# The triangular inverse of a chunked scan: 32-blocks multiplied in 32x32 tiles on TensorE's diagonal, the last level in 64x64 tiles

## The chip, the cores and the metric

The kernel runs on the 8 NeuronCores of one Trainium2 chip, one program on all of them. Each core computes 128 of the 1024 tokens of the output. No core waits for another. The metric is the device time of the slowest core in microseconds (us). All data are float32.

## The reference, cut to what matters

One layer of a hybrid encoder. One projection of the normalised input feeds three groups of heads (RWKV-7 in both directions, 2-D neighbourhood attention with 4 heads, latent attention with 8 heads); their outputs are joined, projected, normalised and put through a SwiGLU FFN. The part that the change touches is the RWKV-7 scan:

```python
def step(S, inp):
    r_t, w_t, k_t, v_t, a_t, b_t = inp
    sa = jnp.einsum('bhvk,bhk->bhv', S, a_t)
    S_new = S * w_t[:, :, None, :] + sa[..., None] * b_t[:, :, None, :] + v_t[..., None] * k_t[:, :, None, :]
    y = jnp.einsum('bhvk,bhk->bhv', S_new if inclusive else S, r_t)
    return S_new, y
```

It has 4 heads of 64 channels and runs over 1024 tokens, once forwards and once backwards.

## The kernel before

**Chunks.** The scan is done in chunks of 128 tokens. A core needs nine chunk computations g = 0 to 8: seven others (0 to 6), whose effect on the state is passed on, and its own chunk in both directions (7 and 8). In a chunk the recurrence becomes a triangular system: for each of the four heads a strictly triangular 128x128 matrix (the tile NT) has to be inverted. TensorE (PE) multiplies, VectorE (DVE) and ScalarE (ACT) take the results out of PSUM, GpSimd (POOL) masks.

**The inverse.** It is built from blocks. The first step takes the 8x8 blocks on the diagonal (mask BLOCK) and inverts them with three products P2, P4, P8. Then come levels of doubling, 3 (8 to 16), 4 (16 to 32), 5 (32 to 64) and 6 (64 to 128), each a pair of products G and D (at level 6 G6 and DT6). Up to level 5 everything lies inside 32x32 or 64x64 blocks of the diagonal. The results are kept compact: XC, RS, NC and GC hold for each partition and head only the 32 columns of its own block. The left operands are full 128x128 matrices per head: LV holds NT times the mask of a level, and XT the transposed blocks spread on the diagonal over zeros. A product of four heads is written by `each`: per head one 128x128 left operand against the compact columns of all four heads together, 128 columns wide. Of what comes out only each head's own 32 columns are used (`own_columns`).

**Work between two products.** After P2, P4, P8, D3 and D4, DVE adds or copies the PSUM result (L1065 to L1070) and `spread_blocks` (L1127) transposes the four 32-row parts into the diagonal blocks of XT, four instructions. After G3, G4, G5 and G6 ACT copies (L752, L750). After D5 there are three or four small DVE copies and two transposes (L1076 to L1083). At NC, POOL masks NT with BLOCK, `compact` (L1120) transposes the four blocks, and DVE adds the unit blocks (L1035). POOL also masks the levels: LV3 behind NC, LV4 after P2, LV5 after G3, LV6 after G4, each 128x512 (L551), and clears XT once per chunk (L561).

**Order.** From 193 us on, four lists of jobs are merged into one `plan` before the program is built: the chunks with even g, the chunks with odd g, the passing on of the state (Z), and the attention heads (S, E, PT, PV, OT, WV and others). Each engine goes through the plan in this order and takes its own part of each job. The planner keeps a clock for each of PE, ACT and DVE with the costs of a table WEIGHTS (us of PE, ACT, DVE per kind of job), and takes next the job that could start first on PE, attention 0.05 us less urgent. The jobs of a chunk are

```python
[("NK0", g), ("NK1", g), ("AB", g), ("KV", g), ("NC", g), ("P2", g), ("P4", g)] + [("KAV", g)] * (not own) +
[("P8", g), ("G3", g), ("D3", g), ("G4", g)] + [("RR0", g)] * own + [("D4", g), ("G5", g)] + [("RR1", g)] * own +
[("D5", g), ("G6", g), ("DT6", g)] + ([("KAV", g), ("U", g), ("Y", g)] if own else [("W", g)] + [("M", g)] * (g > 0) + [("N", g)])
```

Results of scan jobs go in turn to the PSUM banks 5, 6 and 7. Two chunks are in work at once, one of each list, in two sets of buffers. Behind the stage the heads' outputs and the scan's are projected (L1539, L1555), normalised, and the FFN follows (L1599, L1585); its first weights (w_gate) are asked for behind the last head.

Lines of PE used below: L1417 is `each`; L1425 the products NK and RR; L1440 the transposes AB and KV; L1472 KAV; L1485 M; L1496 N; L1502 Z; L1329, L1341, L1354 the scores, the transposes and the values of attention. Each float32 product shows as two records of LDWEIGHTS and two of MATMUL.

## Time and profile before

| what | value |
|---|---|
| median of 3 runs | 609.93 us (609.12 to 611.61) |
| the profiled execution's own time | 611.15 us |
| its span on the slowest core | 609.6 us (cores: 604.3 to 609.6) |
| PE, DVE, ACT, POOL busy | 531.5, 306.4, 149.3, 81.0 us |
| mean granted TensorE clock of that core | 0.967 |

The profiled execution is one run with the hardware profiler; all durations come from its slowest core, core 1. A group of rows gives an engine's busy time and how often an operation ran. PE is TensorE's products, PEld its weight loads, which run beside the products. The ends of products are modelled, and they are pipelined: two in a row start closer together than one lasts. "Idle before" is the time an engine stood still ahead of an instruction, with the instruction that ended the wait.

### The profile page before, as it was taken

The page shows a single profiled execution, that of the slowest core. Times are in us where ns is not written, and L with a number is a line of the kernel's source. Part 1 is how long each engine was busy: PE and PEld are TensorE (multiplying, and loading weights), DVE is VectorE, ACT ScalarE, POOL GpSimd, SP SyncE. Part 2 cuts the span into 40 slices and gives each one's busy share as a digit, 9 for nine tenths or more (in the row PEclk, how much of TensorE's full clock was granted, in tenths as well). Part 3 has the DMA queues.
Part 4 walks back from the last instruction along what each step waited for, and adds up shares of the span by engine and source line. Part 5 has one row for each costly group of instructions (what it writes and reads, how often), then busy time and mean ns, then how long its engine had stood idle before and what let it go on. Part 6 is the DMA issues. An engine that isn't in the chain of part 4 may idle for free.

```text
span 609.6 us, 8904 instructions; the slowest of 8 cores (604.3 to 609.6 us)
## 1 busy us (share of the span) xinstructions
PE 531.5 (87%) x2966; PEld 388.6 (64%) x2966; DVE 306.4 (50%) x781; ACT 149.3 (24%) x342; POOL 81.0 (13%) x81
## 2 busy tenths in 40 slices
PE   0689999989997889879799988978988699999994
PEld 0588666658785778767677877857874244444461
DVE  5724332299796776655676785598433500000003
ACT  2721322232441412223332321321121110000001
POOL 1000000010151620240212330231000000000000
PEclk9879999999997999999999999999998799999999
DMA  7929411114104000052000000000207999999700
GB/s 243 323 71 282 154 36 35 34 52 139 37 1 160 31 2 1 1 152 109 1 2 1 2 2 2 1 1 2 91 15 240 314 329 311 333 316 325 243 1 34
DMA packets 25739, 67.49 MB, mean 111 GB/s; under 512 B 1808, under 2 KB 4240, under 8 KB 25568
## 3 DMA queue, kind: packets, MB, share of 16 engines
q1 hardware_dynamic: 25696, 66.92, 34.0%
q8 instruction: 26, 0.43, 0.3%
q14 instruction: 17, 0.14, 0.1%
HBM read 66.39 MB, written 0.52 MB: 110 GB/s over the span
## 4 chain that ended last, share of the span: by engine, by line
PE 73%; DVE 14%; issue 6%; ACT 4%; DMA 1%; DVEq 1%; POOL 0%; ACTq 0%; SPq 0%; POOLq 0%
PE psum L1290 19%; PE psum L1599 13%; PE psum L1417 12%; PE psum L1585 6%; PE psum L1425 4%; DVE arena L1127 3%; PE psum L1354 2%; PE psum L1329 2%; PE psum L1539 2%; DVE stats L805 2%; PE psum L1440 1%; PE psum L1341 1%; PE psum L1401 1%; PE psum L1267 1%; PE psum L1252 1%
## 5 line engine op out<-in xcount | busy, mean ns | idle before, releaser
L1290 PE MATMUL psum<-arena 128*128 128x130 f32 (+3 forms) x624 | 133.6, 376 | 1.3 <-DVE arena L853 1.3
L1417 PE MATMUL psum<-arena 128*128 128x128 f32 (+1 forms) x864 | 110.3, 278 | 24.0 <-DVE arena L1127 13.2
L1417 PEld LDWEIGHTS psum<-arena 128*128 128x128 f32 (+1 forms) x864 | 100.6, 189 | 37.0 <-issue 34.8
L1290 PEld LDWEIGHTS psum<-arena 128*128 128x128 f32 x624 | 99.8, 194 | 33.5 <-issue 1.4
L1599 PE MATMUL psum<-arena 128*128 128x512 f32 (+1 forms) x192 | 80.0, 573 | 1.7 <-DVE arena L1212 1.7
L551 POOL TENSOR_TENSOR arena<-arena,consts 128x512 f32<-128x512 f32 x45 | 57.1, 1272 | 180.8 <-PE psum L1417 123.1
L1599 PEld LDWEIGHTS psum<-arena 128*128 128x128 f32 x192 | 37.1, 196 | 40.6 <-issue 39.9
L1127 DVE STREAM_TRANSPOSE arena<-arena 32x128 f32<-32x128 f32 x180 | 54.5, 303 | 6.9 <-DVE arena L1065 0.5
L1222 DVE TENSOR_TENSOR arena<-psum,arena 128x512 f32<-128x512 f32 (+1 forms) x6 | 3.9, 647 | 102.7 <-PE psum L1599 102.7
L1585 PE MATMUL psum<-arena 128*128 128x512 f32 x88 | 38.8, 593 | 0.8 <-ACT arena L781 0.8
L642 ACT ACTIVATE arena<-psum 128x130 f32<-128x130 f32 (+3 forms) x39 | 13.1, 375 | 101.6 <-PE psum L1290 101.6
L1252 PE MATMUL psum<-consts,arena 128*128 128x128 f32 (+1 forms) x72 | 13.8, 375 | 21.7 <-ACT arena L581 21.3
L1585 PEld LDWEIGHTS psum<-arena 128*128 128x128 f32 x88 | 16.7, 190 | 21.1 <-issue 21.1
L1252 PEld LDWEIGHTS psum<-consts,arena 128*128 128x128 f32 (+1 forms) x72 | 13.2, 207 | 22.2 <-issue 22.1
L787 ACT ACTIVATE arena<-psum 128x512 f32<-128x512 f32 (+1 forms) x6 | 3.4, 561 | 88.3 <-PE psum L1599 88.3
L865 DVE TENSOR_SCALAR arena<-arena,stats 128x1024 f32<-128x1024 f32 x4 | 3.0, 753 | 41.6 <-ACT arena L642 41.6
L1425 PE MATMUL psum<-arena 64*128 64x128 f32 x176 | 23.5, 298 | 0.0
L869 DVE SCALAR_TENSOR_TENSOR arena<-arena,par 128x128 f32<-128x128 f32 x80 | 21.9, 347 | 1.1
L1354 PE MATMUL psum<-arena 128*128 128x128 f32 (+1 forms) x168 | 21.0, 277 | 0.9 <-ACT arena L699 0.9
L1425 PEld LDWEIGHTS psum<-arena 64*128 64x128 f32 x176 | 20.3, 200 | 2.2 <-issue 1.0
L1055 DVE TENSOR_TENSOR arena<-psum,consts 128x256 f32<-128x256 f32 x44 | 16.2, 419 | 10.5 <-PE psum L1425 10.4
L1354 PEld LDWEIGHTS psum<-arena 128*128 128x128 f32 x168 | 19.8, 192 | 2.2 <-issue 2.0
(244 smaller groups left out, 610.6 us busy)
## 6 DMA issues: line engine op xcount, KB each, us to landing
arena<-in_w_in SPq DMA_DIRECT2D x25, 512.0 KB, 5.1
arena<-in_w_down SPq DMA_DIRECT2D x22, 512.0 KB, 15.3
arena<-in_w_gate SPq DMA_DIRECT2D x5, 2048.0 KB, 21.5
arena<-in_w_up SPq DMA_DIRECT2D x5, 2048.0 KB, 25.4
arena<-in_x SPq DMA_DIRECT2D x8, 512.0 KB, 9.7
arena<-in_w_out SPq DMA_DIRECT2D x8, 512.0 KB, 8.3
arena<-in_rows SPq DMA_DIRECT2D x6, 512.0 KB, 15.5
arena<-in_lora SPq DMA_DIRECT2D x9, 256.0 KB, 7.5
```

Source lines behind the costliest of these rows:

```text
L551: pool.tensor_tensor(grp[buf(g)]["LV"][slot], grp[buf(g)]["NT"], cst(mask).unsqueeze(1).to_broadcast([P, 4, P]), ALU.mult).then_inc(*scan_ ...
L642: ins = act.activation(proj[name][:, first:first + w], psum[:, 3 * (n % 2) + g, 0:w], ACT.Copy)
L869: v.scalar_tensor_tensor(out=dst[:, s], in0=p3[:, s, first:first + P], scalar=pcol(mu, SLOTS * j + s), in1=dst[:, s], op0=ALU.mult, op1=AL ...
L1055: ins = v.tensor_tensor(dst[:, e::2], b4[:, 2 * j:2 * j + 2], mask2, ALU.mult)
L1127: ins = v.transpose(dst[rows, :, rows], src[rows])
L1252: mm = pe.transpose(psum[:, k, P * j:P * j + rows], x_ring[t][0:rows, P * k:P * k + P], ident[0:rows, 0:rows])
L1290: mm = pe.matmul(psum[:, 3 * (n % 2) + g, 0:cols], w_ring[n % RING][:, k, :], hT[:, k, first:first + cols], start=(k == 0), stop=(k == KT ...
L1354: mm = pe.matmul(psum[:, 4, 0:64 if what == "na" else P], prob_t[:, P * s:P * s + P], right, start=(s == 0), stop=(s == keys - 1))
L1417: mm = pe.matmul(b[0:cols, width * h:width * h + width], left(h), right(h), start=True, stop=True)
L1425: mm = pe.matmul(b[:, P * (2 * j + hp):P * (2 * j + hp) + P], x[rows, hp, g], y[rows, hp, at_y], start=True, stop=True)
L1585: mm = pe.matmul(psum[:, 2 + hf], act_t[:, n % 2, i - tiles[0]], w_down[i][:, HALF * hf:HALF * hf + HALF], start=(i == 0), stop=(i == FT - 1))
L1599: mm = pe.matmul(psum[:, 4 + 2 * (n % 2) + j, 0:w], mix_t[:, k], ff_ring[s][:, w * k:w * k + w], start=(k == 0), stop=(k == KT - 1))
```

## The change

The jobs P2, P4, P8, G3, D3, G4 and D4 are now multiplied as 16 products instead of four: for each head one product for each of the four 32-row blocks, with the 32x32 left block and the 32 compact columns at rows 32q to 32q + 32, written to the same rows of PSUM, at the head's columns. The left operands are compact too: LV shrinks to three masks of 128 x (4 x 32), XTC holds the transposed blocks, and DVE makes it by one transpose of 128 partitions in place of four of 32. D4 still spreads into XT, since G5, D5, G6 and DT6 use parts of full matrices: G5 and D5 take two 32x32 tiles a head (rows 0 and 64 to rows 32 and 96, and rows 32 and 96), G6 a 64x64 tile from rows 0 to 64 to rows 64 to 128, DT6 one the other way. G5 and G6 read NT itself, without masks, and G5 waits only for the sum XC, not for D4's transposes. At NC, ACT copies the four diagonal blocks of NT into a compact tile ND; DVE masks it with BLOCK, transposes and adds; POOL masks it for levels 3 and 4 in one operation. XT and XA are cleared once ahead of the plan. The constants shrink from 1568 to 1024 columns. The table WEIGHTS gets new costs for these kinds, so the order of the plan can be another.

```diff
-                   "AB": (0.43, 0.53, 0), "KV": (0.43, 0.53, 0), "NC": (0, 0, 1.25), "P2": (0.86, 0, 1.25), "P4": (0.86, 0, 1.5),
-                   "P8": (0.86, 0, 1.25), "G": (0.86, 0.2, 0), "D": (0.86, 0, 1.25), "D5": (0.86, 0, 1.0), "DT6": (0.7, 0, 0.2),
+                   "AB": (0.43, 0.53, 0), "KV": (0.43, 0.53, 0), "NC": (0, 1.2, 0.7), "P2": (0.4, 0, 0.55), "P4": (0.5, 0, 0.75),
+                   "P8": (0.4, 0, 0.55), "G": (0.4, 0.25, 0), "G5": (0.25, 0.5, 0), "G6": (0.5, 0.4, 0), "D": (0.4, 0, 0.55),
+                   "D4": (0.4, 0, 1.5), "D5": (0.25, 0, 0.9), "DT6": (0.5, 0, 0.25),
...
+            for b in range(2):
+                pool.memset(grp[b]["XT"], 0.0)
+                pool.memset(grp[b]["XA"], 0.0).then_inc(*scan_p.mark("XT", b))
...
                 if kind == "NC":
-                    pool.wait_ge(*scan_v.at("NK1", g))
-                    if g >= 2:
-                        pool.wait_ge(*scan_done.at("N", g - 2))
-                    masked(g, "BLOCK", 0, "BLOCK")
-                    pool.memset(grp[buf(g)]["XT"], 0.0).then_inc(*scan_p.mark("XT", g))
-                    masked(g, "LV3", 1, "LV3")
+                    m = grp[buf(g)]
+                    pool.wait_ge(*scan_a.at("ND", g))
+                    pool.tensor_tensor(m["LV"][:, 1:3], m["ND"].unsqueeze(1).to_broadcast([P, 2, 4, 32]), small("LV3", 2),
+                                       ALU.mult).then_inc(*scan_p.mark("LV", g))
...
-                elif kind in ("P2", "G3", "G4"):
-                    level = {"P2": 4, "G3": 5, "G4": 6}[kind]
-                    pool.wait_ge(*scan_done.at(kind, g))
-                    masked(g, f"LV{level}", level % 2, f"LV{level}")
...
+                if kind == "NC":
+
+                    m = grp[buf(g)]
+                    act.wait_ge(*scan_v.at("NK1", g))
+                    for q in range(4):
+                        rows = slice(32 * q, 32 * q + 32)
+                        ins = act.activation(m["ND"][rows], m["NT"][rows, :, rows], ACT.Copy)
+                    ins.then_inc(*scan_a.mark("ND", g))
...
+                elif kind == "G5":
+                    for at0 in (32, 96):
+                        rows = slice(at0, at0 + 32)
+                        ins = act.activation(m["GC"][rows], b[rows, 0:P].rearrange("p (h c) -> p h c", h=4), ACT.Copy)
...
-                    v.wait_ge(*scan_p.at("BLOCK", g))
-                    compact(m["NC"], m["LV"][0]).then_inc(*dve_own.mark())
+                    v.wait_ge(*scan_a.at("ND", g))
+                    v.tensor_tensor(m["LV"][:, 0], m["ND"], small("BLOCK", 1), ALU.mult).then_inc(*dve_own.mark())
                     own()
+                    v.transpose(m["NC"], m["LV"][:, 0]).then_inc(*dve_own.mark())
...
                     own()
-                    ins = spread_blocks(m["XT"], m["RS"][:, :, 32:64])
+                    ins = v.transpose(m["XTC"], m["RS"][:, :, 32:64])
...
+                elif kind == "D4":
+
+                    v.tensor_tensor(m["XC"], b32, m["XC"], ALU.add).then_inc(*scan_v.mark("XC", g))
+                    v.wait_ge(*scan_v.at("XC", g))
+                    v.wait_ge(*scan_p.at("XT", 1))
                     ins = spread_blocks(m["XT"], m["XC"])
                 elif kind == "D5":
 
-                    v.wait_ge(*scan_p.at("zero"))
-                    v.tensor_copy(m["RS"][:, :, 32:64], b32).then_inc(*dve_own.mark())
+                    v.tensor_copy(m["RS"][:, :, 32:64][32:64], b32[32:64]).then_inc(*dve_own.mark())
+                    v.tensor_copy(m["RS"][:, :, 32:64][96:P], b32[96:P]).then_inc(*dve_own.mark())
...
+                def tiles(left, right, width=32, quarters=((0, 0), (1, 1), (2, 2), (3, 3))):
+
+
+                    for h in range(4):
+                        for i, o in quarters:
+                            rows = slice(32 * i, 32 * i + 32)
+                            mm = pe.matmul(b[32 * o:32 * o + 32, width * h:width * h + width], left(rows, h, o), right(rows, h), start=True,
+                                           stop=True)
                     return mm
...
-                    mm = each(lambda h: m["LV"][0][:, h], lambda h: m["NC"])
+                    mm = tiles(lambda rows, h, o: m["LV"][rows, 0, h], lambda rows, h: m["NC"][rows, h])
...
-                    mm = each(lambda h: m["XT"][:, h], lambda h: m["RS"][:, h // 2 * 2:h // 2 * 2 + 2])
+                    mm = tiles(lambda rows, h, o: m["XTC"][rows, h], lambda rows, h: m["RS"][rows, h], 64)
...
+                elif kind == "G5":
+                    pe.wait_ge(*scan_v.at("XC", g))
+                    mm = tiles(lambda rows, h, o: m["NT"][rows, h, 32 * o:32 * o + 32], lambda rows, h: m["XC"][rows, h],
+                               quarters=((0, 1), (2, 3)))
+                elif kind == "D5":
+                    pe.wait_ge(*scan_v.at("D4", g))
+                    pe.wait_ge(*scan_a.at("G5", g))
+                    mm = tiles(lambda rows, h, o: m["XT"][rows, h, 32 * o:32 * o + 32], lambda rows, h: m["GC"][rows, h],
+                               quarters=((1, 1), (3, 3)))
+                elif kind == "G6":
+                    pe.wait_ge(*scan_v.at("D5", g))
+                    mm = each(lambda h: m["NT"][0:64, h, 64:128], lambda h: m["XA"][0:64, h], 64, slice(64, P))
```

## Rows read from the trace of the kernel before

**Rows 1.** The page's first part: busy us, share, instructions.

```profile
PE 531.5 (87%) x2966; PEld 388.6 (64%) x2966; DVE 306.4 (50%) x781; ACT 149.3 (24%) x342; POOL 81.0 (13%) x81
```

**Rows 2.** Stretches: length; busy of PE, PEld, DVE, ACT, POOL; clock; DMA; GB/s.

```profile
193.00:457.40 264.40, 231.59 (x1824) 198.36 (x1825) 170.49 (x534) 72.90 (x181) 62.99 (x60) 0.97 0.09 30
457.40:609.60 152.20, 136.74 (x350) 64.57 (x350) 23.01 (x40) 13.68 (x25) 0.00 (x0) 0.96 0.77 245
```

**Rows 3.** Groups of the middle stretch: busy us, mean ns | idle before.

```profile
L1417 PE MATMUL psum<-arena 128*128 128x128 f32 x776 | 102.8, 283 | 23.4 <-DVE arena L1127 13.2 <-ACT arena L752 2.9 <-DVE arena L1035 2.6
...
L551 POOL TENSOR_TENSOR arena<-arena,consts 128x512 f32<-128x512 f32 x45 | 57.1, 1272 | 180.8 <-PE psum L1417 123.1 <-PE psum L1440 43.7 <-DVE arena L1055 14.0
...
L699 ACT ACTIVATE arena<-psum 128x64 f32<-128x64 f32 x8 | 1.8, 223 | 12.2 <-PE psum L1362 12.2
```

**Rows 4.** Timeline 219 to 225 us: start, length, engine, line.

```profile
219.86 2.02 PE L1417 MATMUL psum<-arena 128*128 128x128 f32 x16 [1.32 <-DVE arena L1127]
221.10 0.29 DVE L1070 TENSOR_TENSOR arena<-psum,arena 128x128 f32<-128x128 f32 x1 [1.32 <-PE psum L1417]
221.49 1.25 DVE L1127 STREAM_TRANSPOSE arena<-arena 32x128 f32<-32x128 f32 x4
...
222.86 0.97 PEld L1417 LDWEIGHTS psum<-arena 128*128 128x128 f32 x8 [0.68 <-issue]
222.89 1.13 PE L1417 MATMUL psum<-arena 128*128 128x128 f32 x8 [0.47 <-DVE arena L1127]
...
224.12 0.28 ACT L752 ACTIVATE arena<-psum 128x128 f32<-128x128 f32 x1 [0.94 <-PE psum L1417]
...
224.57 2.92 PE L1417 MATMUL psum<-arena 128*128 128x128 f32 x24 [0.55 <-DVE arena L1127]
```

**Rows 5.** Timeline: DT6 of one chunk, and one Z.

```profile
445.19 0.65 PE L1417 MATMUL psum<-arena 128*64 128x64 f32 x8 [0.62 <-ACT arena L750]
...
404.24 0.45 PE L1502 MATMUL psum<-arena 64*64 64x64 f32 x8 [0.58 <-DVE arena L1099]
```

**Rows 6.** Timeline 256.6 to 258.6 us: three tile forms in a row.

```profile
256.66 1.13 PE L1417 MATMUL psum<-arena 128*128 128x128 f32 x8 [0.73 <-DVE arena L1127]
...
257.72 0.69 PE L1496 MATMUL psum<-arena 128*64 128x64 f32 x16
...
258.33 0.49 PE L1425 MATMUL psum<-arena 64*128 64x128 f32 x2
```

**Rows 7.** Timeline 241 to 243.4 us: DVE after a D5.

```profile
241.92 0.29 DVE L1076 COPY arena<-psum 128x128 f32<-128x128 f32 x1 [1.55 <-PE psum L1417]
...
242.13 0.20 DVE L1077 COPY arena<-arena 32x128 f32<-32x128 f32 x1
...
242.71 0.62 DVE L1083 STREAM_TRANSPOSE arena<-arena 32x128 f32<-32x128 f32 x2
```

**Rows 8.** Timeline 245 to 249 us: an NC; then its group.

```profile
245.67 1.27 POOL L551 TENSOR_TENSOR arena<-arena,consts 128x512 f32<-128x512 f32 x1 [12.27 <-PE psum L1440]
...
247.05 1.25 DVE L1120 STREAM_TRANSPOSE arena<-arena 32x128 f32<-32x128 f32 x4 [1.58 <-POOL arena L551]
...
248.40 0.38 DVE L1035 TENSOR_TENSOR arena<-arena,consts 128x128 f32<-128x128 f32 x1
...
L1120 DVE STREAM_TRANSPOSE arena<-arena 32x128 f32<-32x128 f32 x36 | 10.9, 302 | 9.3 <-POOL arena L551 8.9
```

**Rows 9.** DMA queues of the middle stretch: packets, MB, share.

```profile
q8 instruction: 17, 0.28, 0.4%
```

**Rows 10.** Timeline: NK0 of chunk 2 and NK0 of chunk 4 start.

```profile
242.73 1.88 PE L1425 MATMUL psum<-arena 64*128 64x128 f32 x16
...
292.66 1.60 PE L1425 MATMUL psum<-arena 64*128 64x128 f32 x14
```

**Rows 11.** Stretches around a fall of the clock, columns as in rows 2.

```profile
268.40:271.00 2.60, 0.02 (x1) 0.00 (x0) 1.67 (x6) 0.00 (x0) 2.37 (x3) 1.00 1.00 391
273.10:276.50 3.40, 3.40 (x20) 3.40 (x19) 2.59 (x9) 1.16 (x2) 0.51 (x1) 0.58 1.00 386
```

More of the change, by code:

```diff
@@ L54 @@
 BASE = 3
-CONSTS = ["ID", "HEADS", "ONES", "BEFORE", "UPTO", "TURN", "REP", "BLOCK"] + [f"LV{m}" for m in range(BASE, LEVELS)] + ["EYES"]
-CONST_COLS = (len(CONSTS) - 1) * P + 32
+CONSTS = ["ID", "HEADS", "ONES", "BEFORE", "UPTO", "TURN", "REP"]
+SMALL = ["EYES", "BLOCK", "LV3", "LV4"]
+CONST_COLS = len(CONSTS) * P + len(SMALL) * 32
 C_AT = {n: i for i, n in enumerate(CONSTS)}
@@ L135, in pcol, with small @@
             return par[:, at + i:at + i + n]
+        def small(first, n):
+            at0 = len(CONSTS) * P + 32 * SMALL.index(first)
+            x = consts[:, at0:at0 + 32 * n]
+            return x.rearrange("p (n c) -> p n c", n=n).unsqueeze(2).to_broadcast([P, n, 4, 32]) if n > 1 else (
+                x.unsqueeze(1).to_broadcast([P, 4, 32]))
         ident = cst("ID")
@@ L1030, in scan @@
                 if kind == "NC":
-                    v.wait_ge(*scan_p.at("BLOCK", g))
-                    compact(m["NC"], m["LV"][0]).then_inc(*dve_own.mark())
+                    v.wait_ge(*scan_a.at("ND", g))
+                    v.tensor_tensor(m["LV"][:, 0], m["ND"], small("BLOCK", 1), ALU.mult).then_inc(*dve_own.mark())
                     own()
-                    v.tensor_tensor(m["RS"][:, :, 0:32], m["NC"], eyes, ALU.add).then_inc(*scan_v.mark(*job))
+                    v.transpose(m["NC"], m["LV"][:, 0]).then_inc(*dve_own.mark())
+                    own()
+                    v.tensor_tensor(m["RS"][:, :, 0:32], m["NC"], small("EYES", 1), ALU.add).then_inc(*scan_v.mark(*job))
                     return
@@ L1114, in scan @@
                     ins.then_inc(*scan_v.mark("Y0"))
-            def compact(dst, src):
-                for q in range(4):
-                    rows = slice(32 * q, 32 * q + 32)
-                    ins = v.transpose(dst[rows], src[rows, :, rows])
-                return ins
             def spread_blocks(dst, src):
@@ L1411, in scan, with each @@
                 b = psum[:, BANK[job]]
-                def each(left, right, width=P, cols=P):
+                def each(left, right, width=P, rows=slice(0, P)):
                     for h in range(4):
-                        mm = pe.matmul(b[0:cols, width * h:width * h + width], left(h), right(h), start=True, stop=True)
+                        mm = pe.matmul(b[rows, width * h:width * h + width], left(h), right(h), start=True, stop=True)
+                    return mm
+                def tiles(left, right, width=32, quarters=((0, 0), (1, 1), (2, 2), (3, 3))):
[4 more added lines that the diff above has]
+                                           stop=True)
                     return mm
@@ L1447, in scan @@
                 elif kind == "P8":
                     pe.wait_ge(*scan_v.at("P4", g))
-                    mm = each(lambda h: m["XT"][:, h], lambda h: m["XC"])
-                elif kind in ("G3", "G4", "G5", "G6"):
+                    mm = tiles(lambda rows, h, o: m["XTC"][rows, h], lambda rows, h: m["XC"][rows, h])
+                elif kind in ("G3", "G4"):
                     level = int(kind[1])
-                    pe.wait_ge(*scan_p.at(f"LV{level}", g))
-                    pe.wait_ge(*scan_v.at({3: "P8"}.get(level, f"D{level - 1}"), g))
-                    mm = each(lambda h: m["LV"][level % 2][:, h], lambda h: m["XA"][:, h // 2 * 2:h // 2 * 2 + 2] if level == 6 else m["XC"])
-                elif kind in ("D3", "D4", "D5"):
+                    pe.wait_ge(*scan_p.at("LV", g))
+                    pe.wait_ge(*scan_v.at("P8" if level == 3 else "D3", g))
+                    mm = tiles(lambda rows, h, o: m["LV"][rows, level - 2, h], lambda rows, h: m["XC"][rows, h])
+                elif kind in ("D3", "D4"):
@@ L1456, in scan @@
                     pe.wait_ge(*scan_a.at(f"G{kind[1]}", g))
-                    mm = each(lambda h: m["XT"][:, h], lambda h: m["GC"])
+                    mm = tiles(lambda rows, h, o: m["XTC"][rows, h], lambda rows, h: m["GC"][rows, h])
+                elif kind == "G5":
[10 more added lines that the diff above has]
+                    mm = each(lambda h: m["NT"][0:64, h, 64:128], lambda h: m["XA"][0:64, h], 64, slice(64, P))
```

50 lines of the change are left out of this document (21 added, 29 removed).

## The prediction, made before the change was run

> **What bounds the kernel.** I read the page's busy times first [rows 1]: PE works 87% of the 609.6 us span. The stretches come next [rows 2]. The change lies in the middle one, 193.0 to 457.4 us, where two lists of chunk inversions and the attention heads share PE. It lasts 264.4 us; PE is busy for 231.6 of it, DVE 170.5, ACT 72.9, POOL 63.0. So PE is the bound there, with 32.8 us of gaps, and DVE is not. The third view groups the lines of this stage [rows 3]. The jobs the diff touches (P2, P4, P8, G3 to G6, D3 to D5: ten per chunk, nine chunks, four products each, two records a product) are the 720 records that share 776 at L1417 with the seven W jobs; L1417 has 110.3 us of PE. Of PE's gaps at this line, 13.2 us end on the four-part DVE transpose L1127 that lies between two such jobs. POOL's L551 waits for PE and is seldom waited for.
>
> The timeline shows one turn of the chain alone [rows 4]. A P job starts on PE at 219.86, DVE reads its result at 221.10, its last transpose ends at 222.74, the next job starts at 222.89: 3.03 us a turn, of which PE's product is 1.24 and the four transposes 1.25. A G job (PE 222.89, ACT 224.12, next PE 224.57) is 1.68 us.
>
> **Parts one by one: PE.** A job today: eight loads in 0.97 us, mean 0.19 [rows 4], so one record in (0.97 - 0.19) / 7 = 0.111 us and 0.89 us a job. The cost of a small tile is not in this trace; its nearest rows are products with 64 columns [rows 5]. DT6 has all products in one 64-wide tile: eight records in 0.65 us with 0.22 for the last, 0.061 a record. Z has its products on the two 64x64 tiles of the diagonal in turn: eight records in 0.45 us, 0.033 a record. So two diagonal tiles do run together. With 32 columns a record streams half as much: 0.031 us alone, 0.015 in pairs, 0.008 if all four diagonal tiles run together. 32 records then cost 1.0, 0.5 or 0.25 us. I take 0.25, since Z gives its full factor of two with the tiles sharing one PSUM bank, and keep 0.5 and 1.0 as bounds.
>
> Changing tile form costs time that no line names [rows 6]: the last record of the job at 256.66 starts at 256.66 + 1.13 - 0.275 = 257.515, and the 64-wide N job only at 257.72, 0.205 later instead of 0.111. After N (last record at 257.72 + 0.69 - 0.22 = 258.19) the next form starts at 258.33, 0.14 later instead of 0.06. I charge 0.19 us a job for in and out.
>
> - P2, P8, G3, D3, G4, D4: 0.89 - 0.25 - 0.19 = 0.45 us saved each, 2.7 a chunk.
> - P4, with 64 moving columns, 32 records at 0.015: 0.89 - 0.49 - 0.19 = 0.2.
> - G5 and D5 have only two tiles per head, 16 records at 0.015: 0.89 - 0.25 - 0.19 = 0.45 each, 0.9.
> - G6, four products in one 64x64 tile, eight records at 0.061: 0.89 - 0.49 - 0.19 = 0.2. DT6 keeps its width: nothing.
>
> That is 4.0 us a chunk, 36 for nine. Where two lists put small jobs side by side, a switch pair falls away; a third of 81 jobs at 0.19 would add 5. I keep those 5 for the range.
>
> **DVE, ACT and POOL.** P2, P4, P8 and D3 replace four transposes of 32 partitions by one of 128. No row has that form. From below it costs one transpose of 32 partitions, 0.30 us, from above four of them, 1.25. A copy takes 0.20 us on 32 partitions and 0.29 on 128 [rows 7], so I take 0.30. DVE loses 0.95 us at four places and about 0.6 in NC: 40 us in all, off the bound, but on the chain of each chunk. D4 keeps its four transposes, and G5 starts on XC before them, so they now lie beside G5 and its ACT copies. D5 gets one 32-partition copy more, 0.2 us. NC's POOL mask (1.27 us), then DVE's transposes (1.25) and its add (0.38) [rows 8] become four ACT copies of 32 partitions (0.22 each, ACT's smallest copy in the stage [rows 3]; 0.28 from above), one DVE product, one transpose and one add: about 3.1 us becomes 2.3. ACT gets some 10 us and had 191 free. Behind its new wait for NK1 are queued whatever the plan puts after NC, copies of the other list and the exponentials of attention; PE waits for those, 1 us later at most, and takes the work of the other streams meanwhile. The memsets of XT and XA come once, ahead of the plan, long before the first D4. POOL loses nearly all its masks, 45 at 1.27 us, which nobody waited for except in NC (8.9 us [rows 8]); that goes too. The smaller table of constants is loaded before any use. PE fetches more instructions: 17 fetches of 16 KB in the stage now [rows 9], one in 15 us; some 13 more stay hidden.
>
> **The chain.** Added up from such turns [rows 4, 7, 8], a chunk alone takes 6.2 (NK to NC) + 5 x 3.03 + 3 x 1.68 + 2.8 (D5) + 1.8 (G6) + 1.3 (DT6) + 2.9 (W, M, N) = 35 us. From the start of one chunk of the even list to the next it takes 242.73 to 292.66 us, 49.9 [rows 10]; the rest is waiting for PE. After: P2, P8 and D3 save 1.6 each, P4 1.4, G3 and G4 0.7 each, D4 with G5 2.4, D5 0.5, G6 0.4, NC 0.8: 12 us, so 23. Five chunks in that list save 60 us of latency, more than PE saves in work. So PE stays the bound.
>
> **Sum.** PE work 231.6 - 36 = 195.6 us. PE's share was 231.6 / 264.4 = 0.876. At the same share the stage takes 223 us. The chain part falls from 35 of 49.9 us (0.70) to 23 of 42 (0.55), which leaves more slack to fill; I take a share of 0.885, so 221 us: 43 to 44 us less. What lies behind the stage hangs on its end and moves with it: w_gate is issued behind the last head at 457.3, and the FFN is full of PE work. The profiled execution took 611.15 us, with 1.5 beside its span; 611.15 - 44 = 567. It lies 0.2% above the median of 609.93, so 566.
>
> **Rivals.**
> *Tiles in sequence (slower).* A record would cost 0.031 us however many tiles there are. Six jobs 1.0 + 0.19 - 0.89 = 0.30 worse, 1.8 a chunk; P4 1.95 + 0.19 - 0.89 = 1.25 worse; G5, D5 and G6 0.6 better: 2.4 worse a chunk, 22 us, at the same share 25: 635. It decides from 0.023 us a 32-column record on. Z's 0.033 against 0.061 speaks against it; that only two tiles are seen together, never four, for it. The Trainium skill (TensorEngine Tiling (Array Packing), Gotcha 1: PSUM Pressure) says that different row tiles cannot access one PSUM bank at the same time, and here all four write one bank; by it this rival holds. Z's two row tiles write one bank too, so the trace disagrees, at least for outputs on different partitions. Chance 0.06.
>
> *The order or DVE takes over.* If the 128-partition transpose costs 1.25 us, the chain saves 8 instead of 12 us, and the order written by the planner fits the chip worse; PE's share falls to 0.80: 195.6 / 0.80 = 244, 20 us less: 590. For it: 13.2 us of gaps already end on DVE [rows 3]. Against: DVE is busy for only 64% of the stage. Chance 0.20.
>
> *The clock.* From 273.1 to 276.5 us the granted clock was 0.58, nearly all of it at the lower level of 1.2 GHz, after PE had all but stood still from 268.4 to 271.0 [rows 11]; such a fall costs 1.7 us. If smaller jobs leave PE idle more often, ten more falls cost 17: 583. Shorter chains speak against longer gaps. Chance 0.08.
>
> *All of it.* Few switches are paid and the slack is filled to 0.92: 190 / 0.92 = 207, 57 less: 553. Chance 0.10.
>
> **Numbers.** The forecast has 0.56, with 552 to 580 of its own (two tiles together instead of four adds 0.25 x 54 + 0.24 x 9 = 16 us of work, the upper end). The range 550 to 594 takes in the second and third rival. A measurement of this kernel can tell about 0.5%, 3 us. Slower: tiles in sequence and the worst of order and clock together, 0.07; within 0.5%: 0.03; faster 0.90.
>
> **What would show it.** Afterwards the small jobs show as groups of 32 records in 0.4 to 0.5 us; DVE's transposes have 128x128 at 0.3 us; POOL's masks fall below 10 us; the stage lasts about 221 us with PE busy for some 195. I am wrong if a small job of 32 records takes over 0.7 us, if a 128-partition transpose takes over 1 us, or if PE's share of the stage falls under 0.83.

## The result: 3% slower, where 7% faster was predicted

The changed kernel takes 630.65 us (median of 5 runs), the kernel before 611.61 us beside it. The ratio is 1.028, with a 95% interval of 1.023 to 1.034. The prediction was 566 us, in a range of 550 to 594; the result lies on the other side. In many executions one die of the chip runs 4 to 5% slower, sometimes more, whatever the kernel, so where core times are compared below, they are medians over the cores of undisturbed dies: 607 us before, 624.3 us after.

The page of the changed kernel's profile (slowest core, core 2; its run took 634.32 us), busy times first and then two lines of the 40 slices:

```profile
PE 541.0 (86%) x4622; PEld 381.5 (60%) x4622; DVE 269.3 (43%) x664; ACT 162.1 (26%) x387; POOL 28.4 (4%) x38
...
PE   0689999899987989779859798985987699999994
...
PEclk9889999999997575865858899698557989999999
```

DVE and POOL lost what they should lose against [rows 1]. PE did not: 541.0 us busy instead of 531.5, although 36 us of work were to be taken out. The clock line tells why. From slice 13 to slice 30, the stretch of the scan, it reads 5 to 8 in most places.

The stretches, with the columns of [rows 2]:

```profile
0.00:193.00 193.00, 162.88 (x799) 124.96 (x800) 113.54 (x209) 62.97 (x137) 19.50 (x25) 0.97 0.37 114
193.00:475.00 282.00, 238.16 (x3464) 188.86 (x3462) 130.27 (x409) 85.43 (x226) 8.87 (x14) 0.73 0.11 36
475.00:632.80 157.80, 140.00 (x363) 67.69 (x362) 25.51 (x46) 13.68 (x25) 0.00 (x0) 0.94 0.69 223
```

The stage was to last 221 us with PE busy for 195.6. It lasts 284.6 us up to the last product of the scan at 477.6, with PE busy for 240.8 and idle for 43.8. The granted clock is 0.73 in place of 0.97. It has two levels, 0.5 (1.2 GHz) and 1.0 (2.4 GHz), so a mean of c over a length L means L x (1 - c) / 0.5 at 1.2 GHz: in the stage 155 us (131 to 149 on six other cores, 124 on the last), where before had 9 to 18.

**The small jobs did what was forecast.** Rows of the timeline: P4, one job of 32 columns with the product behind it, and two such jobs in a row.

```profile
262.55 0.65 PE L1432 MATMUL psum<-arena 32*32 32x64 f32 x32
...
265.86 0.45 PE L1432 MATMUL psum<-arena 32*32 32x32 f32 x32
266.24 0.69 PE L1524 MATMUL psum<-arena 128*64 128x64 f32 x16
...
282.26 0.78 PE L1432 MATMUL psum<-arena 32*32 32x32 f32 x64
```

32 more records cost 0.78 - 0.45 = 0.33 us, 0.010 us each, with the switch of form left out; 0.008 was forecast, 0.023 was break-even. Four diagonal tiles do run together. The 0.45 us are the busy length of a job; from its start to the start of the next product are 266.24 - 265.86 = 0.38 us. The Trainium skill (TensorEngine Tiling (Array Packing), Gotcha 1: PSUM Pressure) says that different row tiles cannot access one PSUM bank at the same time; here four row tiles write one bank, on different partitions, at that pace, so the trace disagrees.

**The same products take longer elsewhere.** Timeline and groups of the stage, attention's full-size products and the NK products:

```profile
272.81 3.78 PE L1401 MATMUL psum<-arena,consts 64*128 64x512 f32 x4
276.52 0.65 PE L1432 MATMUL psum<-arena 32*32 32x32 f32 x32
...
443.12 2.07 PE L1441 MATMUL psum<-arena 64*128 64x128 f32 x8
...
L1407 PE MATMUL psum<-arena 128*128 128x512 f32 x16 | 11.0, 824 | 0.1
L1335 PE MATMUL psum<-arena 96*128 96x512 f32 x16 | 10.6, 800 | 3.9 <-DVE arena L1029 3.9
```

Before, the last two groups (there L1401 and L1329) had means of 604 and 602 ns, and the first product took 2.0 us. The change touches none of these. At 1.2 GHz the small job costs only 0.65 instead of 0.45 us; most of the loss is paid by its neighbours. The groups of the stage (193.0 to 457.4 us before, to 477.6 after) can be added up to see how much. First the changed jobs' line before, then their two lines after (the first and the last also hold the products W and U, which did not change):

```profile
L1417 PE MATMUL psum<-arena 128*128 128x128 f32 (+1 forms) x864 | 110.3, 278 | 24.0 <-DVE arena L1127 13.2 <-ACT arena L752 2.9 <-DVE arena L1035 2.6
...
L1432 PE MATMUL psum<-arena 32*32 32x32 f32 (+1 forms) x2304 | 44.6, 218 | 20.4 <-issue 6.0
...
L1423 PE MATMUL psum<-arena 64*64 64x64 f32 (+2 forms) x216 | 32.5, 319 | 4.9 <-DVE arena L1097 2.9
```

These lines fall from 110.3 to 77.1 us. All the other lines of PE, with the same products as before, add up to 143.6 us before and 183.2 after, 40 us more. W and U within the first and last line go from some 9.4 to 15.1 us. So the changed jobs themselves went from 101 to 62 us, 39 less, and everything else takes 45 us more. (Groups overlap a little, so the sums, 254 and 260, lie above PE's busy time.)

**The other engines.** DVE's 128-partition transposes cost 0.31 us as forecast, ACT's four copies at NC 0.30 each instead of 0.22:

```profile
L1080 DVE STREAM_TRANSPOSE arena<-arena 128x128 f32<-128x128 f32 x18 | 5.6, 312 | 1.9
...
L1040 DVE TENSOR_TENSOR arena<-arena,consts 128x128 f32<-128x128 f32 x9 | 3.5, 384 | 23.0 <-ACT arena L721 23.0
...
L721 ACT ACTIVATE arena<-arena 32x128 f32<-32x128 f32 x36 | 11.0, 304 | 0.4
```

DVE at NC now waits 23.0 us for these copies (before, 8.9 us for POOL [rows 8]). It is idle time of DVE; PE was busy in 19 of the 23.0 us.

**Where PE stands still** in the stage: the longest waits (in total, times, longest), and a stop in the middle of a job.

```profile
PE psum L1432 <- issue: 6.0, 3, 3.2
PE psum L1432 <- DVE arena L1134: 5.4, 1, 5.4
PE psum L1335 <- DVE arena L1029: 3.9, 3, 1.9
...
439.06 0.39 PE L1432 MATMUL psum<-arena 32*32 32x32 f32 x6 [0.50 <-DVE arena L1083]
...
442.67 0.52 PE L1432 MATMUL psum<-arena 32*32 32x32 f32 x10 [3.22 <-issue]
...
q8 instruction: 30, 0.49, 0.7%
```

"Issue" is time in which nothing in the profile holds PE back. It falls mostly inside jobs of many small records. All but one of the stops over 0.5 us on the eight cores end 2.2 to 2.7 us after a fetch of 16 KB of instructions started (the one shown: fetch at 440.24, PE goes on at 442.67). This ties them to the fetches; no run tests it. The stage has 30 fetches in place of 17 [rows 9], just the 13 more that were forecast, but they don't seem to be all hidden: such stops make up 7 us on this core, 2 to 5 on others, 0.4 before.

**The order changed.** The last attention head's last product ends at 434.5 us (w_gate is asked for at 434.93) and the scan's at 478.3; before, the scan's ended at 452.9 and the head's at 456.9. In the last 40 us only the chains of the scan are left, and they run at half clock:

```profile
437.78:477.60 39.82, 33.35 (x330) 30.81 (x330) 11.39 (x38) 3.64 (x11) 0.00 (x0) 0.51 0.13 47
```

Behind the stage little changed: from the FFN's first product to the end are 127.5 us before and 127.3 after, and the projections between the stage and it take 28 us instead of 25.

### The profile page after: what moved, and what is told of

Same layout as the page of the kernel before. It is cut to its first block, busy times and chain, and to the rows that moved or that the text cites. A ratio compares the mean times of both kernels' runs of the same rounds, so it can differ in the third digit from the quotient of the medians.

```text
span 632.8 us, 12068 instructions; the slowest of 8 cores (619.2 to 632.8 us)
## 1 busy us (share of the span) xinstructions
PE 541.0 (86%) x4622; PEld 381.5 (60%) x4622; DVE 269.3 (43%) x664; ACT 162.1 (26%) x387; POOL 28.4 (4%) x38
## 4 chain that ended last, share of the span: by engine, by line
PE 75%; DVE 11%; issue 7%; ACT 5%; DMA 1%; DVEq 0%; SPq 0%; ACTq 0%
PE psum L1296 18%; PE psum L1627 12%; PE psum L1613 6%; PE psum L1432 5%; PE psum L1423 5%; PE psum L1441 4%; PE psum L1360 4%; PE psum L1335 3%; PE psum L1347 2%; PE psum L1500 2%; PE psum L1567 2%; PE psum L1456 2%; DVE stats L812 1%; PE psum L1407 1%; DMA arena<-in_x 1%
## 5 line engine op out<-in xcount | busy, mean ns | idle before, releaser
L1296 PEld LDWEIGHTS psum<-arena 128*128 128x128 f32 x624 | 99.6, 194 | 33.5 <-issue 1.4
L1432 PE MATMUL psum<-arena 32*32 32x32 f32 (+1 forms) x2304 | 44.6, 218 | 20.4 <-issue 6.0
L1627 PEld LDWEIGHTS psum<-arena 128*128 128x128 f32 x192 | 36.9, 195 | 40.6 <-issue 39.8
L1432 PEld LDWEIGHTS psum<-arena 32*32 32x32 f32 x2304 | 36.1, 124 | 38.7 <-issue 35.4
L1423 PE MATMUL psum<-arena 64*64 64x64 f32 (+2 forms) x216 | 32.5, 319 | 4.9 <-DVE arena L1097 2.9
L1423 PEld LDWEIGHTS psum<-arena 64*64 64x64 f32 (+1 forms) x216 | 28.4, 223 | 11.0 <-issue 10.4
L1613 PEld LDWEIGHTS psum<-arena 128*128 128x128 f32 x88 | 16.6, 190 | 21.1 <-issue 21.1
L1360 PE MATMUL psum<-arena 128*128 128x128 f32 (+1 forms) x168 | 26.3, 319 | 3.4 <-ACT arena L693 2.0
L1441 PE MATMUL psum<-arena 64*128 64x128 f32 x176 | 27.7, 332 | 0.7 <-ACT arena L749 0.5
L1360 PEld LDWEIGHTS psum<-arena 128*128 128x128 f32 x168 | 24.4, 229 | 4.4 <-issue 3.9
L1441 PEld LDWEIGHTS psum<-arena 64*128 64x128 f32 x176 | 24.1, 230 | 2.6 <-issue 1.8
L1335 PE MATMUL psum<-arena 96*128 96x512 f32 (+1 forms) x32 | 20.1, 760 | 3.9 <-DVE arena L1029 3.9
## 6 DMA issues: line engine op xcount, KB each, us to landing
arena<-in_w_down SPq DMA_DIRECT2D x22, 512.0 KB, 15.1
```

The costliest lines, as they stand in the source:

```text
L1296: mm = pe.matmul(psum[:, 3 * (n % 2) + g, 0:cols], w_ring[n % RING][:, k, :], hT[:, k, first:first + cols], start=(k == 0), stop=(k == KT ...
L1335: mm = pe.matmul(psum[:, hf], q_t[rows, h], key_pair[h % 2][rows, HALF * hf:HALF * hf + HALF], start=True, stop=True)
L1360: mm = pe.matmul(psum[:, 4, 0:64 if what == "na" else P], prob_t[:, P * s:P * s + P], right, start=(s == 0), stop=(s == keys - 1))
L1423: mm = pe.matmul(b[rows, width * h:width * h + width], left(h), right(h), start=True, stop=True)
L1432: mm = pe.matmul(b[32 * o:32 * o + 32, width * h:width * h + width], left(rows, h, o), right(rows, h), start=True, stop=True)
L1441: mm = pe.matmul(b[:, P * (2 * j + hp):P * (2 * j + hp) + P], x[rows, hp, g], y[rows, hp, at_y], start=True, stop=True)
```

## Experiments

The theory after these rows: the work saved is there, and the granted clock takes it back, since the stage has more and longer stretches at 1.2 GHz; the new order adds to it. The rivals: the order alone; the new waits and fetches of the small jobs; tiles that run in sequence in some jobs. (A letter for a theory in an expectation holds for that run alone.) All numbers first; the runs follow one by one. "Half clock" is the time at 1.2 GHz in the stage and "idle" PE's idle time in it, per core of the profiled run. The product added as a filler is described at the first run that has it.

| kernel | cores, median us | half clock us | idle us | whole undisturbed runs us |
|---|---|---|---|---|
| before | 607 | 9 to 18 | 31 | 609.1 to 618.5 |
| after | 624.3 | 124 to 155 | 40 to 44 | 628.7 to 634.3 |
| tiles_again | 624.5 | 114 to 155 | 39 to 43 | 630.1, 633.4 |
| before_neworder | 618.0 | 16 to 26 | 37 | 623.4 |
| tiles_oldorder | 613.2 | 115 to 140 | 34 to 36 | 621.2 |
| tiles_fill256 | 625.7 | 57 to 72 | 26 | 629.1, 630.9 |
| before_fill256 | 623.8 | 3 to 10 | 18 | none |
| oldorder_fill128 | 610.7 | 67 to 92 | 25 | 616.6 |
| oldorder_fill256 | 612.6 | 18 to 51 | 22 | 616.2, 616.9 |
| oldorder_fillbehind | 620.9 | 59 | 24 | 628.5 |
| oldorder_tilefill256 | 602.6 | 24 to 49 | 25 | 610.5 to 616.7 |
| oldorder_inturn | 665.5 | 198 to 217 | 20 to 22 | none |
| tiles_urgent | 598.1 (605.9 in the whole run) | 83 to 127 | 33 | 617.8 |
| urgent_fill128 | 606.0 | 72 to 77 | 22 | 609.7, 609.9 |
| urgent_fill256 | 610.3 | 26 to 47 | 21 | 613.0 to 617.3 |
| urgent_tilefill256 | 601.5 | 30 to 57 | 24 | 608.7, 612.4 |

### Added work on PE

**tiles_fill256.** Ahead of each of the 81 small jobs of the inverse, and ahead of its wait, stands one product of the identity with 256 columns of constants; its result is overwritten.

```diff
+                if kind in ("P2", "P4", "P8", "G3", "D3", "G4", "D4", "G5", "D5"):
+                    pe.matmul(b[:, 0:256], ident, consts[:, P:P + 256], start=True, stop=True)
```

> The changed kernel, and ahead of the wait of each of the 81 jobs P2, P4, P8, G3, D3, G4, D4, G5 and D5 one more product on the full array: the identity against 256 columns of constants, into the bank that the job overwrites. That is two records and 0.43 us of TensorE at 2.4 GHz, 35 us in all. Clock theory (the small jobs leave TensorE so little to do that the clock falls): the granted clock of the stage rises from 0.73 to over 0.9 and the kernel gets faster although it does more, to 600 to 618 us. Order theory (attention ends early and the chunks run alone) and instruction theory (TensorE waits for its instructions): the work is added and the time grows, to 640 to 665 us.

Measured: a ratio of 1.022 (1.019 to 1.025) against 1.025 (1.020 to 1.030) without the filler in the same call. The stage of core 3:

```profile
193.00:470.40 277.40, 251.20 (x3624) 186.69 (x3624) 130.27 (x410) 85.31 (x225) 8.82 (x13) 0.88 0.09 31
```

The added products are some 35 us of work for PE (0.43 us each from start to start in the timeline below), and the time hardly moves. Half clock falls from 114 to 155 us to 57 to 72. Neither expectation came: the clock theory had a clock over 0.9 and a gain, to 600 to 618 us, and the others a loss, to 640 to 665; it was 0.88 and 629.1 to 630.9. The direction of the clock is the first theory's, the time lies between. It could also be that such products are nearly free in any kernel, since PE idles ahead of these jobs. That needs a control:

**before_fill256.** The same two lines in the kernel before.

> The control: the kernel before, in its own order, with the same added product of 256 columns ahead of the same 81 jobs of the inverse (35 us at 2.4 GHz). Before has 9 to 26 us at 1.2 GHz in the stage, so there is next to nothing for the added work to give back. Theory A (in the changed kernel the added products cost little because they bring the clock back): here they cost what they take less what falls into idle time, which shrinks from 31 us to some 20: 20 to 30 us more, cores at 625 to 640 us, as against 2 us in tiles_fill256. Theory B (added products are nearly free in any version, because TensorE idles ahead of these jobs anyway): cores at 607 to 613 us, as before.

Measured: cores at 623.8 us against 606.5 in the same call, 17 us more. The stage of core 3, and a piece of its timeline with the filler (L1429) between the old jobs:

```profile
193.00:464.70 271.70, 253.59 (x1945) 217.95 (x1943) 165.81 (x523) 71.99 (x178) 62.92 (x60) 0.99 0.07 22
...
221.21 0.60 PE L1429 MATMUL psum<-consts 128*128 128x256 f32 x2
221.64 1.05 PE L1417 MATMUL psum<-arena 128*128 128x128 f32 x8
```

The clock had nothing to give back there, and 17 us are what is left of the added work once idle time has shrunk from 31 to 18. In the changed kernel idle time shrinks by 15 us, 2 more, and the same work costs 1 us (625.7 against 624.5). So 14 to 16 us came from the clock, for some 70 us less at 1.2 GHz. The control shows that the clock pays for the added work; the first run alone did not. The control's 17 us are 3 under its expectation's lower end.

### The order

**tiles_oldorder** and **before_neworder** exchange the planner: `order_events` and the table WEIGHTS of before in the changed kernel, and the other way round.

```diff
-... "NC": (0, 1.2, 0.7), "P2": (0.4, 0, 0.55), "P4": (0.5, 0, 0.75), "P8": (0.4, 0, 0.55), "G": (0.4, 0.25, 0), ...
+... "NC": (0, 0, 1.25), "P2": (0.86, 0, 1.25), "P4": (0.86, 0, 1.5), "P8": (0.86, 0, 1.25), "G": (0.86, 0.2, 0), ...
```

> The changed kernel with the planner and its costs as they were before, so the plan has the old order. Order theory: back to 600 to 612 us. Clock theory: the small jobs are the same, the clock of the stage stays under 0.85 and the time within 12 us of 630. Instruction theory: as many instructions, 625 to 635 us.

> The kernel before with the planner and the costs of the changed kernel, so only the order of the plan is new. Order theory: 620 to 635 us, slower than before. Clock theory: TensorE has its full work, the clock stays at 0.95 or more, and the time is within 8 us of 611.

Measured: the old order takes 11 us off the changed kernel (613.2 against 624.5), the new one adds 10.5 us to the kernel before (618.0 against 607.5). The stages of core 1 of the one and of core 0 of the other:

```profile
193.00:452.20 259.20, 222.85 (x3436) 174.51 (x3435) 128.20 (x405) 84.64 (x223) 8.82 (x13) 0.77 0.08 23
```

```profile
193.00:459.30 266.30, 229.29 (x1801) 196.61 (x1800) 164.95 (x523) 72.51 (x180) 62.82 (x60) 0.97 0.10 30
```

The order is one part, the same in both kernels, and not the main one: in the old order the changed kernel is still 6 us above before, with PE at clock 0.77. The new order in the old kernel leaves the clock at 0.97, so it isn't the order that lets it fall. With the new order in the old kernel attention ends at 426 to 431 us and the scan at 459 to 465, so the scan is left alone at the end, as in the changed kernel. As whole runs, 621.2 us is above the order theory's 600 to 612 for tiles_oldorder and within the clock theory's 12 us of 630. The 623.4 us of before_neworder is in the order theory's range, with the clock that the clock theory had and more time than it allowed. Each theory has a part.

**tiles_again** is the changed kernel once more, in the call of these runs.

> The changed kernel once more, as the anchor for the three others on the same chip: 628 to 634 us by every theory.

Measured: a ratio of 1.025 (1.020 to 1.030), as at first.

**tiles_urgent** keeps the new costs and makes attention give way more.

```diff
-        NEAR, LESS_URGENT = 0.28, 0.05
+        NEAR, LESS_URGENT = 0.28, 0.25
```

> The changed kernel with the new costs, and attention 0.25 us less urgent in the planner instead of 0.05, so that no scan job is left behind the last head (25 in the changed kernel). Order theory: what the new order lost comes from the chunks left alone at the end, so 605 to 615 us. If it comes from ScalarE and VectorE work that the plan puts in another order, not from the end, 618 us or more.

Measured: cores at 598.1 us, 26 us under the change. But this program's cores differ so much by themselves that leaving out slower dies favours its quick cores: in its one whole run the median of all eight is 605.9 us (589.8 to 616.3), 19 us under. The gain lies between the two. The whole run, 617.8 us, falls just between the expectation's 605 to 615 and its 618. The stage of core 1 in the profiled run is the shortest seen:

```profile
193.00:426.40 233.40, 200.84 (x3416) 160.25 (x3415) 127.25 (x405) 83.36 (x217) 8.83 (x13) 0.82 0.07 22
```

The cores of one and the same program differ by 24 us there, and they line up by the clock: 588.8 us at 82.6 us of half clock, 612.4 at 126.6. That is 0.54 us per us. The whole run shows the same: 589.8 us at a mean clock of 0.914, 616.3 at 0.871. The metric is the slowest of eight cores, so that run takes 617.8 us.

### How the clock comes back

**oldorder_fill256** and **oldorder_fill128** put the filler, with 256 and with 128 columns, into the old order.

> The changed kernel in the old order (as in tiles_oldorder, some 612 us on an undisturbed die) and ahead of each of the 81 small jobs one product of the identity with 256 columns of constants, 35 us of TensorE at 2.4 GHz. Clock theory: time at 1.2 GHz in the stage falls from some 120 to some 60 us and pays for the added work; 606 to 618 us on an undisturbed die. If the clock were a side effect and the work counted in full, 640 us or more.

> As oldorder_fill256 with 128 columns: 18 us of added work at 2.4 GHz. Clock theory: some 90 us at 1.2 GHz in the stage, 605 to 616 us on an undisturbed die. If only the added work counted, 630 us.

Measured: 612.6 and 610.7 us. Half clock falls with the size: 115 to 140 us without, 67 to 92 with 128 columns, 18 to 51 with 256. The added work costs next to nothing, and it wins next to nothing, which is what the clock theory expected for both sizes. Within oldorder_fill256 the cores again line up: 598.8 us at 17.6 us of half clock, 615.8 at 51.2, so 0.51 us per us.

**oldorder_inturn** issues the 16 products of a job block by block instead of head by head, so that neighbours share a tile. The products are the same.

```diff
-                    for h in range(4):
-                        for i, o in quarters:
+                    for i, o in quarters:
+                        for h in range(4):
```

> The changed kernel in the old order, with the products of a small job issued block by block (four heads on one tile, then the next tile) instead of head by head (four tiles in turn). The same products, tiles, instructions, waits and results; only neighbours now share a tile. If the four diagonal tiles run together in the changed kernel, a job of 32 records grows from 0.45 us to about 1.0 to 1.2 us here (0.031 a record). If the clock follows how long TensorE streams, it recovers, with less than 40 us at 1.2 GHz in the stage, and the time is 605 to 625 us although each job takes over twice as long; if it follows how much of the array is lit, it stays at some 120 us at 1.2 GHz and the time is 640 us or more.

Measured: cores at 665.5 us. A small job (core 2, half clock), and the stage:

```profile
260.77 1.35 PE L1431 MATMUL psum<-arena 32*32 32x32 f32 x32
```

```profile
193.00:503.40 310.40, 288.19 (x3449) 236.38 (x3447) 131.13 (x409) 85.21 (x222) 8.83 (x13) 0.67 0.07 24
```

Two things follow. Tiles one after the other take 1.35 us where the change takes 0.65 at the same clock, so tiles in sequence are out as a cause: in the change they run together. And PE has fewer gaps here (22 us idle, 288 busy) while the granted clock is lower still, 0.67 over the stage. Neither of the two counts expected for half clock came (under 40 us, or some 120): it is 198 to 217 us.

**oldorder_tilefill256** replaces the filler by four products of 32x32 tiles on the diagonal, each with 256 columns (at G5 one quarter off it, as the job's own).

```diff
+                    for i in range(4):
+                        r, q = slice(32 * i, 32 * i + 32), (i ^ 1 if kind == "G5" else i)
+                        pe.matmul(b[32 * q:32 * q + 32, 0:256], ident[r, 32 * q:32 * q + 32], consts[r, P:P + 256], start=True, stop=True)
```

> The changed kernel in the order of before, and ahead of each of the 81 small jobs the same 256 columns of constants as the added product of oldorder_fill256, but multiplied as four products of 32x32 tiles, one for each quarter of the partitions, which can stand in the array at once: the same time of TensorE (0.43 us if all four run together, 35 us in all), on one quarter of the array's cells. Theory A (what counts is how much of the array works): the granted clock doesn't recover; 115 us or more at half clock per core, and with 35 us of work more than the older order alone, cores at 625 to 650 us. Rival C (what counts is how long TensorE streams without a gap, whatever part of the array): as the full products did, 18 to 50 us at half clock and cores at 600 to 616 us. If the four products of a job run one after the other, they take 1.7 us a job and the run is over 680 us, which would tell neither.

Measured: cores at 602.6 us, 10 us better than with the full product. Timeline of core 1, filler and job:

```profile
256.94 0.63 PE L1446 MATMUL psum<-consts 32*32 32x256 f32 x8
257.39 0.47 PE L1431 MATMUL psum<-arena 32*32 32x32 f32 x32
```

The four run together (0.63 us for eight records). The clock came back with a quarter of the array's cells at work: 24 to 49 us of half clock, where the full product left 18 to 51. Theory A's expectation (cores at 625 us and more, 115 us at half clock) was wrong, and rival C's came: a filler on small parts of the array helps at least as well as one on the whole. The medians of the eight cores are 30 us of half clock here and 46 with the full product. At 0.5 us per us that is 8 of the 10 us between the two, by estimate. Why the clock comes back further, these runs don't tell; this filler also saves the two switches of form around each job.

**oldorder_fillbehind** puts the full filler behind the job's wait, as the first line of `tiles`, so that it fills no wait.

```diff
                 def tiles(left, right, width=32, quarters=((0, 0), (1, 1), (2, 2), (3, 3))):
+                    pe.matmul(b[:, 0:256], ident, consts[:, P:P + 256], start=True, stop=True)
```

> As oldorder_fill256, but the added product of 256 columns stands behind the small job's wait, directly ahead of its small products, instead of ahead of the wait: the same 34 us of added work, and none of the time in which TensorE waits for an eviction is filled. It tells apart what lets the clock fall. Theory G (the gaps in front of the small jobs): the gaps stay, so the clock stays low, with 90 us or more at half clock and cores at 635 to 650 us. Theory S (the small products themselves, too little streaming between two gaps): it recovers as in oldorder_fill256, to 20 to 55 us at half clock; the idle time stays at 35 us in place of 22, so cores are at 618 to 628 us.

Measured: 59 us of half clock on the two undisturbed cores, and cores at 620.9 us, 8 above oldorder_fill256. The stage of core 2:

```profile
193.00:464.00 271.00, 247.44 (x3624) 183.31 (x3623) 131.11 (x410) 85.39 (x224) 9.80 (x16) 0.89 0.09 31
```

Most of the time at 1.2 GHz goes (115 to 140 down to 59) without a single wait filled directly. But the idle time was to stay at 35 us and is 24: an added product delays what follows, and the next result is then already there. So the gaps shrank here too, and the run doesn't part the gaps from the small products cleanly.

### A version that beats both?

**urgent_fill128, urgent_fill256 and urgent_tilefill256** join the urgent order with the three fillers, by the same lines as above.

> The changed kernel with both findings so far put in: in the planner a job of the scan loses 0.25 instead of 0.05 of urgency during attention, so the scan is put earlier, and ahead of each of the 81 small jobs of the inverse stands one added product of the identity with 256 columns of constants (0.43 us at 2.4 GHz, 35 us in all), whose result is overwritten. Theory A (the granted clock took the gain, and small parts of the array let it fall): the time at 1.2 GHz in the stage falls from the 83 to 127 us of the urgent order to 20 to 50 us per core; half of the difference, 30 to 40 us, comes back, less what of the 35 us is not in idle time (some 10): cores at 585 to 595 us and a run at 590 to 605 us, the fastest of all. Theory B (the clock's loss is spread over time in which PE waits anyway): the added products cost what they take, and the run is at or above the urgent order's 618 us.

> As the last, with 128 added columns in place of 256 (0.21 us each, 17 us in all). Theory A, by the two sizes in the older order (607.7 to 611.5 us at 67 to 92 us of half clock with 128, 598.8 to 615.8 at 18 to 51 with 256): between the urgent order and the last, 595 to 608 us, with 50 to 80 us at half clock. Theory B: about 10 us above the urgent order.

> The urgent order with the added columns as four products of 32x32 tiles, which in the older order left cores at 602.6 us (median) where the full product left them at 612.6. If the two gains add, cores are at 596 to 602 us with 25 to 45 us at half clock and the run at 604 to 610 us, the only version that could beat the kernel before measurably; if the added work merely replaces what the clock gives (as the full product did in the urgent order: cores at 610.3 against 598.1 without it), cores are at 602 to 610 us.

Measured: urgent_fill256 has a ratio to before of 1.002 (0.996 to 1.007), and oldorder_tilefill256 0.9995 (0.994 to 1.005). urgent_fill128 has two runs at 609.7 and 609.9 us, urgent_tilefill256 two at 608.7 and 612.4; before had 610.1 to 618.5 beside the first two and oldorder_tilefill256, and no such run beside the last. The core medians of 601.5 and 602.6 us are 1% under before, but the spread between cores eats it. Theory A had the half clock right (26 to 47 us) and the time wrong: 585 to 595 us a core was expected with the full filler, 610.3 came, 4 to 12 us above the urgent order without it. In this order the added work isn't paid for by the clock in full, and Theory B's 618 us or more was missed only by little (613.0 to 617.3). No version is shown to beat the kernel before; as whole runs these four are 2 to 3.5% faster than the change as made.

## Why the prediction was wrong, step by step

- **Cost of a small job, rival "tiles in sequence": right.** 0.44 us forecast with both switches (0.25 + 0.19); measured are 0.38 from its start to the next product's, and the switch in, some 0.09 by [rows 6], comes on top: 0.47. At 0.010 us a record the four tiles run together; the run in turn shows what the rival would have been.
- **DVE and POOL: right.** 170 to 130 us and 63 to 9. ACT's copies at NC were 0.30 instead of 0.22 us each; ACT's work grew by 12.5 us instead of 10.
- **PE's work: right.** The changed jobs fell from 101 to 62 us in their groups, 39 less where 36 were forecast, although part of them ran at 1.2 GHz.
- **The clock: this step failed.** The prediction said "ten more falls cost 17: 583. Shorter chains speak against longer gaps. Chance 0.08." The count was nearly right: 11 stretches at half clock in the stage of core 2 against 3 before on core 1, eight more. The price was read off one short stretch of 3.4 us [rows 11], which cost 1.7. In the changed kernel a stretch lasts 14 us on average (155 / 11), up to 39. The term of 17 us is 45: PE was busy for 240.8 instead of 195.6 us, and the products that the change doesn't touch account for it, with some 45 us more. In the kernel's time the price is less sure. The slope between cores (0.51 and 0.54 us per us) times some 124 us more of half clock gives 63 to 67; the filler pair (16 us for 70) gives 28. The argument was wrong as well as the size: it looked only at gaps, and the chain does have shorter ones, but oldorder_inturn shows a lower clock in a stage with fewer gaps than before (22 us against 31).
- **The order: under-priced.** "The order or DVE takes over" had 20 us, but through a transpose of 1.25 us that isn't there. What came was the plan itself: 10.5 to 11 us. The new costs make small jobs look cheap and attention runs ahead, so that chains are left over at the end; tiles_urgent, which leaves fewer there, takes back 19 to 26 us, which supports this reading, though its half clock is lower too. That the diff's table changes the order was named in the description of the change and given no term of its own.
- **"Some 13 more stay hidden": the count right, the conclusion wrong by what the trace suggests.** 30 fetches instead of 17, and 2 to 7 us of stops of PE that end just behind a fetch. No run isolates this price.
- **PE's share of the stage: no help.** It was to be 0.885, and "under 0.83" was named as the sign of error. It is 240.8 / 284.6 = 0.846. A busy share counts time at 1.2 GHz as busy, so it hid the very loss.
- **Sum.** Forecast for the stage of core 2: 221 us; measured 284.6. Of the 63.6 us, 45 are busy time (clock) and 18.4 idle time: 43.8 against 25.4. Of the idle time the order explains 6 (31 to 37 in before_neworder), the stops at the fetches 7, and the rest, some 5, is the slack that the prediction expected to fill and that didn't fill.

What stays open: in the kernel's time the price of the clock is known only between 28 and 67 us; how much of its fall is due to the gaps and how much to the small products isn't settled; the price of the fetches wasn't isolated; and why the clock comes back further with the filler of tiles.

## What to carry to other kernels

Work taken out of TensorE isn't time until the granted clock has been read with it: price a change that makes products much smaller by what its full-size neighbours cost at 1.2 GHz, and read the clock by stage before any busy share. When a planner's costs are part of a change, run the new order with the old code and the old order with the new code; here that split off 11 us in two runs. A filler that costs nothing proves something only beside the same filler in a kernel that keeps its clock.

## What the runs showed of the hardware that was not expected

- Products of 32x32 with 32 columns start 0.010 us apart when they go to the four diagonal tiles in turn. The Trainium skill (TensorE: Matmul & The Clock Gate, Part 1: The HAM clock gate (the "warmup" mystery)) says that start-to-start never falls below about 25 ns however few the columns; these rows disagree for products on different tiles (64 records in 0.78 us).
- The granted clock can stay at 1.2 GHz while PE is busy nearly all the time. Stretches of core 2 of the changed kernel, columns as in [rows 2]:

```profile
206.70:223.80 17.10, 16.50 (x329) 14.01 (x330) 7.65 (x27) 6.22 (x14) 2.47 (x5) 0.50 0.01 3
224.00:230.50 6.50, 6.09 (x102) 3.99 (x100) 2.40 (x10) 1.34 (x4) 0.00 (x0) 1.00 0.01 3
...
285.20:305.70 20.50, 20.42 (x218) 14.40 (x217) 9.63 (x28) 3.38 (x8) 0.00 (x0) 0.50 0.01 2
```

- Cores that run one program without waiting for each other differ by up to 26 us (589.8 to 616.3 in tiles_urgent), in line with how long each sits at 1.2 GHz; the kernel before has 5 us between them in the profiled run and up to 13 in others.
- A filler of 256 columns on four 32x32 tiles brings the clock back at least as well as one on the whole array does: 24 to 49 and 18 to 51 us of half clock, in place of 115 to 140.
